# Router logits of a two-branch encoder layer: stationary weights in two column groups, and a fold one step later

### What does this kernel compute?

```python
h = rmsnorm(x, norm_mix)
u = h @ w_in
y_dn = gated_deltanet(u[..., :o_c], ...)          # 4 heads x 128
y_cf = conformer_conv(u[..., o_c:], ...)          # GLU, causal conv of 31 taps, LayerNorm, SiLU
x = x + concatenate([y_dn, y_cf], axis=-1) @ w_out
h = rmsnorm(x, norm_ffn)
p_grp = softmax(h @ w_rg + b_rg)                  # 4 groups
e_logits = h @ w_re + b_re                        # 32 experts, 8 in each group
...                                               # top 1 group, top 2 experts in it, SwiGLU experts
```

### What does the change do?

The 36 router weights are padded with zeros to 64 columns and held stationary; the 256 tokens of `h2T` move. The sum over 1024 is split in two halves, which go to the lower and the upper 64 columns of the array, so that `log_raw` holds 2 x 64 partial rows for 256 tokens. At the head of the next step ScalarE copies this block to `log_sb`; after the first input projection of that step TensorE multiplies it by a constant 0/1 matrix, which adds the halves and turns the result to tokens by 36; VectorE adds the bias in the middle of that step. ScalarE's copy of the transposed rows now waits for the raw products, not for the folded ones. Four steps instead of two are unrolled ahead of the loop, which then has one turn.

```diff
--- before.py
+++ after.py
@@ -41,8 +41,8 @@
 BASE_L = 5
 BASE = 1 << BASE_L
 N_BASE = P // BASE
-C_ID, C_TRI, C_STRICT, C_ONES, C_LOW, C_BLK = 0, 1, 2, 3, 4, 5
-N_CONST = 6
+C_ID, C_TRI, C_STRICT, C_ONES, C_LOW, C_BLK, C_FOLD = 0, 1, 2, 3, 4, 5, 6
+N_CONST = 7
 
 
 class Signal:
@@ -1236,7 +1236,10 @@
 
     w_cf, w_o = env["w_cf"], env["w_o"]
     nm_bc, xt = env["norm_mix_rows"], env["x_group"]
-    w_r = sb("w_router", [P, KD, N_LOGIT])
+    W_HALF = P // 2
+    w_r = sb("w_router", [P, KD, W_HALF])
+    log_sb = sb("logit_halves", [P, G_TOK])
+    fold = consts[:, C_FOLD * P:C_FOLD * P + N_LOGIT]
     b_r = sb("b_router_rows", [P, N_LOGIT])
     nf_bc = sb("norm_ffn_rows", [P, D])
     taps, cols = env["dw_taps"], env["cf_columns"]
@@ -1262,6 +1265,7 @@
 
     v4 = lambda b: b[:, :].rearrange("p (h n) -> p h n", h=4)
     ring, outb, bStat, bLog = banks[0:4], banks[4:6], banks[6], banks[7]
+    log_raw, log_rows = bLog[:, 0:G_TOK], bLog[:, G_TOK:G_TOK + 2 * N_LOGIT]
     mean_v, var_v = bStat[:, 0:G_TOK], bStat[:, G_TOK:2 * G_TOK]
 
     sem = env["sem"]
@@ -1274,6 +1278,7 @@
     mean_full, var_full = Signal(sem("p2_mean_full")), Signal(sem("p2_var_full"))
     out_full = Signal(sem("p2_out_full"), 4)
     h2_full, log_full = Signal(sem("p2_h2_full"), 4), Signal(sem("p2_logits_full"))
+    raw_full, raw_taken = Signal(sem("p2_logit_halves_full")), Signal(sem("p2_logit_halves_taken"))
     x_sq, x_ln, x_rs = Signal(sem("p2_x_sq"), 2, 1 - 4), Signal(sem("p2_x_ln"), 1, 1 - 2), Signal(sem("p2_x_rstd"), 1, 1 - 2)
     h_taken, h2_taken = Signal(sem("p2_h_taken"), 4, 1 - 4), Signal(sem("p2_h2_taken"), 4)
     c_sq, v_ln, v_rs = Signal(sem("p2_c_sq")), Signal(sem("p2_v_ln")), Signal(sem("p2_v_rstd"))
@@ -1286,8 +1291,8 @@
     hist = Signal(sem("p2_history"))
     ahead = dict(
         sync=[x_in, ydn_in, res_in, x2_out, h2_out],
-        tensor=[h_full, glu_full, mean_full, var_full, out_full, h2_full, log_full],
-        scalar=[x_sq, x_ln, x_rs, h_taken, h2_taken, c_sq, v_ln, v_rs, silu_c, sigm, x2_sq, x2_ln, x2_rs],
+        tensor=[h_full, glu_full, mean_full, var_full, out_full, h2_full, log_full, raw_full],
+        scalar=[x_sq, x_ln, x_rs, h_taken, h2_taken, raw_taken, c_sq, v_ln, v_rs, silu_c, sigm, x2_sq, x2_ln, x2_rs],
         vector=[x_nrm, h2_nrm, centred, c_nrm, glu, conv, x2_sum, logit, hist],
         gpsimd=[])
     env["x2_out"], env["h2_out"], env["logit"] = x2_out, h2_out, logit
@@ -1303,11 +1308,11 @@
             self.steady = steady
 
     def over_steps(eng, body):
-        for s in (0, 1):
+        for s in range(4):
             body(Step(s, s % 2))
-        with eng.Fori(0, (NG - 4) // 2) as i:
-            body(Step(i * 2 + 2, 0, True))
-            body(Step(i * 2 + 3, 1, True))
+        with eng.Fori(0, (NG - 6) // 2) as i:
+            body(Step(i * 2 + 4, 0, True))
+            body(Step(i * 2 + 5, 1, True))
         for s in range(NG - 2, NG + 2):
             body(Step(s, s % 2))
 
@@ -1323,7 +1328,7 @@
 
         for dst, src in ((nf_bc, env["norm_ffn"].partition_broadcast(P)), (b_r, env["b_router"].partition_broadcast(P))):
             eng.dma_start(dst[:, :], src).then_inc(params_in, 16)
-        eng.dma_start(w_r[:, :, :], env["w_router"].rearrange("(k p) n -> p k n", p=P)).then_inc(params_in, 16)
+        eng.dma_start(w_r[:, :, 0:N_LOGIT], env["w_router"].rearrange("(k p) n -> p k n", p=P)).then_inc(params_in, 16)
         def body(it):
             s = it.s
             if it.norm:
@@ -1358,6 +1363,13 @@
                     ins = eng.transpose(ring[n][:, q * P:(q + 1) * P], src[:, j, k * P:(k + 1) * P], ident)
                 ins.then_inc(full.sem, 1)
 
+        def fold_logits(g):
+            raw_taken.after(eng, g)
+            logit.after(eng, g - 1)
+            for j in range(2):
+                ins = eng.matmul(log_rows[:, j * N_LOGIT:(j + 1) * N_LOGIT], log_sb[:, j * P:(j + 1) * P], fold, start=True, stop=True)
+            ins.then_inc(log_full.sem, 1)
+
         def glu_unit(it, b):
             for part in range(2):
                 c = b + part * CB
@@ -1378,6 +1390,8 @@
             if it.proj:
                 h_taken.after(eng, s + 1)
                 glu_unit(it, 0)
+            if it.steady or s >= 3:
+                fold_logits(s - 3)
             if it.out:
                 c_sq.after(eng, s - 1)
                 if it.steady or s >= 2:
@@ -1425,15 +1439,16 @@
                 h2_taken.after(eng, s - 2)
                 if it.steady or s >= 3:
                     logit.after(eng, s - 3)
-                for j in range(2):
-                    for k in range(KD):
-                        ins = eng.matmul(bLog[:, j * N_LOGIT:(j + 1) * N_LOGIT], h2T[:, k, j * P:(j + 1) * P],
-                                         w_r[:, k, :], start=(k == 0), stop=(k == KD - 1))
-                ins.then_inc(log_full.sem, 1)
-
-        eng.wait_ge(mean_w_in, 1)
+                for k in range(KD // 2):
+                    for part in range(2):
+                        ins = eng.matmul(log_raw[part * W_HALF:(part + 1) * W_HALF, :], w_r[:, part * KD // 2 + k, :],
+                                         h2T[:, part * KD // 2 + k, :], start=(k == 0), stop=(k == KD // 2 - 1))
+                ins.then_inc(raw_full.sem, 1)
+
+        eng.wait_ge(mean_w_in, 2)
         transposes(1, xt, h_full, [], None)
         over_steps(eng, body)
+        fold_logits(NG - 1)
 
     def act(eng):
         def x_norm(g):
@@ -1460,8 +1475,14 @@
                 x2_rs.after(eng, g - 1)
             eng.activation(junk[:, :], x2[1 - it.p][:, j, :], ACT.Square, accum_out=x2ss[:, j:j + 1]).then_inc(x2_sq.sem, 1)
 
+        def take_logits(g):
+            raw_full.after(eng, g)
+            eng.activation(log_sb[:, :], log_raw, ACT.Copy).then_inc(raw_taken.sem, 1)
+
         def body(it):
             s = it.s
+            if it.steady or s >= 3:
+                take_logits(s - 3)
             if it.logits:
                 x2_sq.after(eng, s - 2)
                 eng.activation(x2rs[:, :], x2ss[:, :], ACT.Ln, bias=eps[:, 0:1], scale=1.0 / D).then_inc(x2_ln.sem, 1)
@@ -1496,7 +1517,7 @@
             eng.preload_act_table_set(EXP_LN)
             if it.logits:
                 if it.steady or s >= 3:
-                    log_full.after(eng, s - 3)
+                    raw_full.after(eng, s - 3)
                 take(s - 2, h2_full, h2T, h2_taken)
             if it.out:
                 square_x2(it, 0)
@@ -1508,6 +1529,7 @@
         take(1, h_full, hT, h_taken)
         eng.preload_act_table_set(EXP_LN)
         over_steps(eng, body)
+        take_logits(NG - 1)
 
     def dve(eng):
         def normed(g):
@@ -1570,6 +1592,11 @@
             cs = slice(half * HALF, (half + 1) * HALF)
             eng.tensor_tensor(x2[1 - it.p][:, j, cs], outb[half][:, :], res[:, j, cs], ALU.add).then_inc(x2_sum.sem, 1)
 
+        def add_bias(g):
+            log_full.after(eng, g)
+            eng.tensor_tensor(logits[:, bass.ds(g * 2, 2), :], log_rows.rearrange("p (j n) -> p j n", j=2), mid(b_r[:, :], 2),
+                              ALU.add).then_inc(logit.sem, 1)
+
         def body(it):
             s = it.s
             if it.logits:
@@ -1615,6 +1642,8 @@
             part(4)
             glu_unit(it, 3)
             part(5)
+            if it.steady or s >= 3:
+                add_bias(s - 3)
             add_residual(it, 0, 0)
             part(6)
             add_residual(it, 0, 1)
@@ -1622,15 +1651,12 @@
             add_residual(it, 1, 0)
             part(8)
             add_residual(it, 1, 1)
-            if it.logits:
-                log_full.after(eng, s - 2)
-                eng.tensor_tensor(logits[:, bass.ds((s - 2) * 2, 2), :],
-                                  bLog[:, 0:2 * N_LOGIT].rearrange("p (j n) -> p j n", j=2), mid(b_r[:, :], 2),
-                                  ALU.add).then_inc(logit.sem, 1)
 
         eng.tensor_scalar(mean_w[:, :], ones, 1.0 / CF, None, ALU.mult).then_inc(mean_w_in, 1)
+        eng.memset(w_r[:, :, N_LOGIT:], 0.0).then_inc(mean_w_in, 1)
         eng.wait_ge(params_in, 16 * N_PARAMS)
         over_steps(eng, body)
+        add_bias(NG - 1)
 
     def started(name, program):
         def run(eng):
@@ -2423,6 +2449,7 @@
     row, col = n[:, None], n[None, :]
     parts = [row == col, row <= col, row < col, row >= 0 * col]
     parts += [(row > col) & (row // BASE == col // BASE), -1.0 * (row // BASE == col // BASE)]
+    parts += [row % (P // 2) == col]
     shape_consts = _np.concatenate([m.astype(_np.float32) for m in parts], axis=1)
     arrays = {"shape_consts": shape_consts}
     low, high, pair = col % TOK == row, col % TOK + TOK == row, col % TOK == row % TOK
```

### Where does the old version spend its time?

One profiled execution on the slowest core, in us unless ns is written; L12 is line 12 of the kernel. 1 busy time (PEld: TensorE's weight loads), 2 busy tenths in 40 slices (PEclk: granted clock), 3 DMA queues, 4 the chain that ended last, 5 costly groups with the idle time before them and its releaser, 6 DMA issues.

```text
span 2407.1 us, 41831 instructions
## 1 busy us (share of the span) xinstructions
PE 2223.7 (92%) x13792; PEld 1544.5 (64%) x13793; DVE 1415.4 (59%) x3863; ACT 776.2 (32%) x1885; POOL 356.6 (15%) x359
## 2 busy tenths in 40 slices
PE   7999999999998589999998849999999999999997
PEld 6878878788787476666774435555555555555553
DVE  2576677677776979989989353333333333333333
ACT  2443443443534242222321212222222232222222
POOL 0000000000000000000000002333333333323332
PEclk9999898898998789999998969999999999999998
DMA  5001001000013222211211174847568944899543
GB/s 192 20 10 38 30 10 38 19 20 29 16 33 99 79 82 79 78 39 41 79 62 62 68 296 168 355 186 271 225 260 324 366 175 167 332 407 375 206 172 111
DMA packets 120280, 338.14 MB, mean 140 GB/s; under 512 B 41640, under 2 KB 56104, under 8 KB 103792
## 3 DMA queue, kind: packets, MB, share of 16 engines
q1 hardware_dynamic: 94896, 278.05, 30.5%
q0 software_dynamic: 25280, 58.79, 7.1%
HBM read 293.75 MB, written 66.06 MB: 149 GB/s over the span
## 4 chain that ended last, share of the span: by engine, by line
PE 67%; issue 17%; DVE 10%; DMA 2%; ACT 1%; POOL 1%; SPq 0%; DVEq 0%; POOLq 0%; ACTq 0%
PE bank L2035 23%; PE bank L2047 11%; PE bank L429 7%; PE bank L1400 7%; PE bank L1365 6%; DVE conv_out L1556 4%; PE bank L2022 2%; PE bank L2043 2%; DMA expert_w<-in_w_up 1%; PE bank L442 1%; PE bank L1430 1%; PE bank L417 1%; PE bank L1358 1%; DVE conv_out L1106 1%; PE bank L1386 1%
## 5 line engine op out<-in xcount | busy, mean ns | idle before, releaser
L2035 PE MATMUL bank<-expert_w,gathered_T 128*64 128x256 f32 x4992 | 576.6, 384 | 11.9 <-issue 5.4
L2035 PEld LDWEIGHTS bank<-expert_w,gathered_T 128*64 128x64 f32 x4992 | 355.3, 138 | 232.0 <-issue 63.7
L429 PE MATMUL bank<-hT,mixer_weights 128*128 128x256 f32 x1536 | 341.5, 381 | 0.0
L429 PEld LDWEIGHTS bank<-hT,mixer_weights 128*128 128x128 f32 x1536 | 288.8, 190 | 39.0
L2047 PE MATMUL bank<-expert_w,hidden_T 128*64 128x512 f32 x1248 | 298.2, 598 | 0.0
L2160 DVE COPY gate_rows<-bank 128x128 f32<-128x128 f32 x156 | 45.5, 292 | 315.7 <-ACT sigmoid_gate L2097 315.7
L1365 PE MATMUL bank<-hT,mixer_weights 128*128 128x256 f32 x896 | 196.4, 380 | 0.7 <-ACT hT L1453 0.7
L1556 DVE SCALAR_TENSOR_TENSOR conv_out<-glu,dw_taps,conv_out 128x256 f32<-128x256 f32 x480 | 192.5, 474 | 0.0
L1365 PEld LDWEIGHTS bank<-hT,mixer_weights 128*128 128x128 f32 x896 | 171.1, 191 | 24.6 <-ACT hT L1453 1.1
L1556 DVE SCALAR_TENSOR_TENSOR conv_out<-qkv,dw_taps,conv_out 128x256 f32<-128x256 f32 x420 | 168.7, 473 | 0.0
L2097 ACT ACTIVATE sigmoid_gate<-bank 128x128 f32<-128x128 f32 x156 | 43.3, 278 | 384.7 <-PE bank L2035 384.7
(11 more groups left out here) (304 smaller groups left out, 3193.7 us busy)
## 6 DMA issues: line engine op xcount, KB each, us to landing
expert_w<-in_w_gate SPq DMA_DIRECT2D x64, 1024.0 KB, 6.8
expert_w<-in_w_up SPq DMA_DIRECT2D x64, 1024.0 KB, 11.8
expert_w<-in_w_down SPq DMA_DIRECT2D x64, 1024.0 KB, 14.7
x_group<-in_x SPq DMA_DIRECT2D x16, 1024.0 KB, 5.1
residual<-in_x SPq DMA_DIRECT2D x8, 1024.0 KB, 9.4
x_rows<-x_mixed SPq DMA_DIRECT2D x8, 1024.0 KB, 5.1
h_rows<-h_ffn SPq DMA_DIRECT2D x8, 1024.0 KB, 7.4
mixer_weights<-in_w_in SPq DMA_DIRECT2D x3, 2048.0 KB, 18.4
```

The source lines that it names most:

```text
L429: ins = eng.matmul(dst[:, (q // 2) * G_TOK:(q // 2 + 1) * G_TOK], w_sb[:, k, c * P:(c + 1) * P], hT[:, k, :], start=(k == 0), stop=(k == K ...
L2035: ins = eng.matmul(bGU[part][q * TOK:(q + 1) * TOK, 0:2 * COLS], xT[:, c, j * TOK:(j + 1) * TOK], wgu[half][:, :, k, at:at + COLS], start= ...
```

### How fast was the old version?

| what | value |
| --- | --- |
| time, median of 3 runs | 2404.83 us (2403.6 to 2408.7) |
| profiled execution | 2409.1 us, of it span 2407.1 us |
| mean granted TensorE clock | 0.948 of full speed |
| busy: PE, PE weight load | 2223.7 us (92%), 1544.5 us (64%) |
| busy: DVE, ACT, POOL | 1415.4 us (59%), 776.2 us (32%), 356.6 us (15%) |
| chain that ended last | PE 67%, issue 17%, DVE 10%, DMA 2%, ACT 1%, POOL 1% |

### What happened to the run time?

The edit saved 0.64% of the run time.

The changed kernel takes 2389.55 us (median of 4 runs, 2387.09 to 2390.32) against 2405.78 us before (4 runs, 2403.6 to 2408.7): ratio 0.9936, 95% interval 0.9923 to 0.9948, or 16.2 us less. The profiled execution took 2389.76 us with a span of 2387.9 us, and a mean granted clock of 0.954 where it was 0.948.

A forecast was written before the change was run, and what follows sets the result against it. TensorE was taken to bound the full steps of the conformer pass. Savings of 5.2 us in steps 2 to 5, 1.7 after steps 6 and 8, 1.9 at the end and 0.5 at the loop's turn made about 9: 2396 us, range 2391 to 2402.

The forecast's parts named there:

- The block in the full steps: Logits products in steps 2 to 5: 3.5 to 1.75 us each, 7.0 us in all, less 1.8 us for four folds: 5.2 us.
- What stands behind the block: Mean products and other work after the logits in the full steps: the forecast had no term for a change there.
- The drain: End of the pass: 0.85 us from the normalisation after step 8 and 1.9 us from the last logits products.
- the release after step 8, The release after step 6: Next normalisation no longer waits for the bias, but ScalarE's raw copy, some 0.9 us, comes first: about 0.85 us saved.
- the last block: Final logits products, 7.05 us at the lower clock: halved, less copy, fold and hand-overs of about 1.6 us, saves 1.9 us.
- The loop's turn: VectorE, released from the logits about 5 us earlier in full steps, hides its gap at the turn: perhaps 0.5 us.
- The rival of the forecast: Longer unrolled code or one-turn loop entry opens TensorE gaps of about 6 us, ending near 2411 us; chance of slower 0.06.

### Why was the prediction too small?

The forecast was 2396 us, about 9 us less than before, with 2391 as the lower end; measured were 2389.55 us, 16.2 less. The direction was right, and so was the mechanism for the block itself. Two steps failed: the sum kept every product behind and around the logits at its old granted clock, which was worth 5.0 us in the full steps, and it gave the end of the pass 2.75 us where 5.72 were measured. The pass is here the conformer pass from the mean products of step 2 to the last bias add: 450.6 us before, 434.1 after.

**The block in the full steps: right, its net worth 1 us too large.** It was said that 32 records of 110 ns would become 16 of about 108 ns, 1.75 us, and a fold of 0.45 us. Measured: 1.88 and 0.37 us. At full clock, four blocks give 4 x (3.50 - 1.88) = 6.5 us; four folds and slightly longer neighbours (mean 1.92 for 1.81 us, variance 1.81 for 1.73) take 4 x 0.56 = 2.2 back. That is 4.2 us, where 5.2 was forecast. Three of the four folds lie in steps 3 to 5, the fourth in step 6. The Trainium skill (TensorEngine Tiling (Array Packing), Performance Considerations, When to Use Tiling) names this very exchange for a moving side of 64 columns or fewer: swap the two sides and use two column groups; under Overview, Theoretical Speedup, it puts the gain of two groups at up to twice the rate. The trace agrees, with 3.50 to 1.88 us, or 2.25 us with the fold.

**What stands behind the block: missed.** The forecast priced the products after the logits as unchanged. In the profile before, the granted clock was at its lower level (1.2 GHz) for most of the mean products behind three of the four blocks of 36 moving columns: 3.14, 2.97 and 3.28 us for work of 1.81 us, 4.0 us in all, with 0.3 us more in the first block and 0.7 us in two of the input projections behind (7.42 and 7.12 us for work of 6.91). TensorE had been busy throughout, with 16 transposes and the logits products. Behind the new block the clock stays at 1.00.

The kernel before with the old products only padded from 36 to 128 moving columns took 2402.4 us beside 2406.0 (ratio 0.9984, interval 0.9974 to 0.9994); the mean products behind all four blocks took 1.73 us at a clock of 1.00, though the blocks still took 3.57 us each. So the narrow moving side brought this low clock, not the block's length, its order or the transfers beside it. In all, the low clock stood behind 10 of 16 blocks of 36 moving columns in four profiles, and behind none of 16 in the four profiles with 128 or 256. What it costs differs from profile to profile accordingly. The narrow side is not all of it, though: step 5's block was left alone in all four profiles with 36 columns, and no run shows why.

**The drain: mis-sized.** The drain runs from the end of step 8's output projection to the last bias add. The forecast gave 0.85 us to the release after step 8 and 1.9 us to the last block, which it kept at the lower clock: 2.75 us. Measured: 16.00 to 10.28 us, 5.72 less. Before, VectorE added the bias of step 8 behind a block of 3.5 us and only then normalised the last group; TensorE stood for 1.6 us, its transposes ran at a clock of 0.67, and the last block at 0.50, 7.05 us. Now the block ends before the reciprocal root is ready, the transposes and the last block run at 1.00, and the block takes 1.97 us. With the old products and only this one bias add moved behind the normalisation, the drain fell to 11.6 us and the time from 2406.8 to 2401.9 us (ratio 0.9984, interval 0.9975 to 0.9993). The changed kernel with VectorE made to wait for the short block as before took 2389.5 us, however, the same as without that wait: either the release or the short block lifts the hold-up, and the change has both.

**The release after step 6: right.** It was put at 0.85 us. From the end of step 6's output projection to the next normalisation the chain took 3.68 us before and 2.74 after, 0.94 less. The fold of that step (0.6 us, counted above) and small shifts behind it took most of it back: the stretch from step 6 to the variance of step 8 is 0.1 us shorter.

**The loop's turn: small, and not for the reason given.** It was said that VectorE's earlier release hides its gap there, worth 0.5 us. VectorE stood for 5.95 us at the turn from one round of the loop to the next, and TensorE waited 1.0 us for the squares of that step; with the variance products slower by 0.3 us behind it, that is 1.3 us, and it went. But the unrolling took the gap away, not the release: with four steps unrolled and nothing else changed the gap was gone too, while VectorE still waited for the logits. That kernel took 2404.1 us beside 2406.0, no difference that can be told. The rival of the forecast, gaps from the longer code, did not come.

**The main cause.** The logits products run in 1.88 us instead of 3.50 and move 256 columns instead of 36. The old products with the late bias add, the unrolling and a moving side padded to 128 columns reached 2397.8 us. The rest of the way to 2389.55, 8.3 us in the times and 5.9 in the pass of the profiles, came with the shorter block; the passes behind, which took from 1006.4 to 1011.5 us in all profiles, may hold part of the 8.3. Of the 16.5 us that the pass lost in the profile, about 9 are the same or fewer records at a higher granted clock: 4.0 + 0.3 + 0.7 behind and in the blocks, 7.05 - 3.50 = 3.5 in the last block, and 3.14 - 2.26 = 0.9 in the last transposes. About 7 are fewer records and shorter waits at an equal clock. The forecast left every clock as it was, so it had no term for the first part; its 9 us stood for the second, with the last block halved at the lower clock.

**What stays open.** How the full clock of the last block divides between the shorter stand of TensorE and the wider moving side: at 128 columns alone that block took 6.12 us, with the wait gone alone 4.66, with both (and the unrolling) 3.85 at a clock of 1.00, where such a block takes 3.50 to 3.57 us in the full steps. The late bias with the unrolling took 2397.5 us with 36 moving columns and 2397.8 with 128, so in the times the clock's share does not show on top of it, though the pass was 2.7 us shorter in the profile. That the clock is worth 5 us in the full steps is therefore read from the profile of one execution; the times show 3.6 us for the padding alone. In that padded run the clock also fell once in the full steps, to 0.57 over the variance products behind a TensorE wait of 2.53 us, which cost 1.4 us and hid part of the gain.

### What carries over to other kernels?

Compare the duration of the same instructions from step to step before costing a block: where 8 equal products take 1.8 us in one step and 3.2 in another, look at the granted clock there, and at what ran just before. Here a product that moved few columns past a full stationary block took as long as one with 128, and it also cost the work behind it; swapping the sides took both away. At the end of a pipeline, where TensorE has no other work, look for a bias add that waits for products ahead of a normalisation on the chain: moving one such add behind it gave 4.9 us here. And where one engine is made faster ahead of a wait that stays, the wait grows: with the clock kept full ahead of VectorE's gap, TensorE waited 2.53 us instead of 0.99.

### What did the runs show of the hardware?

The product of 36 moving columns and that of 128 take the same time behind a stationary load of 128 columns: 3.50 and 3.57 us for 32 records, 109 and 112 ns each. The Trainium skill (TensorE: Matmul & The Clock Gate, LDWEIGHTS (loading the stationary operand)) puts a weight load at its columns over 1.2 GHz, which makes an estimate of 107 ns for 128 of them. The trace agrees where the granted clock was 1.00; at the lower level the last block before took 7.05 us for its 32 records, 220 ns each.

In the full steps the granted clock fell while TensorE's records left no gap: during or right behind 36-column products that follow 16 transposes. It read 0.53 to 0.61 over the 3.0 to 3.4 us of the eight mean products behind, and was back at 1.00 by the variance products. The run with 128 moving columns kept these transposes and kept its clock there, and no run here took them away, so their share is not shown.

The turn of this pass's loop left VectorE without work for 5.72 to 5.95 us in the three profiles whose loop has two turns; in the five whose loop has one turn no such gap stands.
